# Scores two key tiles ahead of the values in the last attention block

## The diff under test

In `attention(gb)`, which makes the list of a block's steps, the scores of block 7 are put two steps ahead of the values; in the other blocks they stay one step ahead. The waits of the instructions and the banks are worked out as before.

```diff
         whole = 4 * sum(weight)
-        out, spent, passed = [("score", gb, 0, 0)], 0.0, 0.0
+        steps = [(h, kt) for h in range(4) for kt in range(nkt)]
+        ahead = 2 if gb == LAST else 1
+        out, spent, passed = [("score", gb) + st for st in steps[:ahead]], 0.0, 0.0
         work = list(work)
         for h in range(4):
             for kt in range(nkt):
-                if kt + 1 < nkt:
-                    out += [("score", gb, h, kt + 1)]
-                elif h < 3:
-                    out += [("score", gb, h + 1, 0)]
+                n = h * nkt + kt + ahead
+                out += [("score", gb) + st for st in steps[n:n + 1]]
                 out += [("value", gb, h, kt)]
```

## The computation

```python
def block(i):
    qi = lax.dynamic_slice_in_dim(q, i * Q_BLOCK, Q_BLOCK, axis=3)
    s = jnp.einsum('bhcqd,bhckd->bhcqk', qi, k).astype(jnp.float32)
    s = jnp.where(mask, s, jnp.finfo(jnp.float32).min)
    p = jax.nn.softmax(s, axis=-1)
    a = (p[:, :, 0] - lam * p[:, :, 1]).astype(v.dtype)
    return jnp.einsum('bhqk,bhke->bhqe', a, v)
...
o = _rmsnorm(o, subln_g) * (1.0 - lam_init)
...
mix = jnp.concatenate([attn_out, sgu_out], axis=-1) @ w_o[l]
x = _layernorm(ALPHA * x + gate1 * mix, ln1_g[l], ln1_b[l])
h2 = x * (1.0 + scale2) + shift2
ffn = _swiglu(h2, w_gate[l], w_up[l], w_down[l])
x = _layernorm(ALPHA * x + gate2 * ffn, ln2_g[l], ln2_b[l])
```

## Baseline

| | |
|---|---|
| median of 3 runs | 1976.71 us (1973.96 to 2224.19) |
| the profiled execution's own time | 1978.21 us |
| its span, slowest core (core 3) | 1977.2 us |
| spans of the 8 cores | 1964.1 to 1977.2 us |
| TensorE matmul busy | 1747.3 us (88%) |
| VectorE busy | 924.3 us (47%) |
| ScalarE busy | 654.9 us (33%) |
| mean granted TensorE clock, core 3 | 0.969 |
| first to last exponential of the last block | 881.9 to 975.9 us |
| exponentials in the last block | 64, median 1.024 us |

### Its profile

One profiled execution on the slowest core, in us unless ns is written; L12 is line 12 of the kernel. 1 busy time (PEld: TensorE's weight loads), 2 busy tenths in 40 slices (PEclk: granted clock), 3 DMA queues, 4 the chain that ended last, 5 costly groups with the idle time before them and its releaser, 6 DMA issues.

```text
span 1977.2 us, 28612 instructions; the slowest of 8 cores (1964.1 to 1977.2 us)
## 1 busy us (share of the span) xinstructions
PE 1747.3 (88%) x10464; PEld 865.6 (44%) x10464; DVE 924.3 (47%) x1878; ACT 654.9 (33%) x1029; POOL 222.2 (11%) x208
## 2 busy tenths in 40 slices
PE   0679788987898888988669999999999999999998
PEld 0344344444443444444334444444444444444443
DVE  1226265763547685764562442615334261532515
ACT  0244446566653456656511111111111111111110
POOL 1203111110111111122220000100000010000001
PEclk9989889999999999999979999999999999999999
DMA  9967511111102111019199120302102020110201
GB/s 188 187 120 86 86 65 44 65 44 65 44 30 97 66 65 64 33 58 146 48 199 190 44 85 12 117 1 75 54 26 103 11 96 22 65 64 11 96 1 64
DMA packets 89052, 145.21 MB, mean 73 GB/s; under 512 B 22099, under 2 KB 59219, under 8 KB 88918
## 3 DMA queue, kind: packets, MB, share of 16 engines
q1 hardware_dynamic: 31670, 106.16, 15.7%
q0 software_dynamic: 57248, 37.23, 14.7%
HBM read 147.04 MB, written 33.55 MB: 91 GB/s over the span
## 4 chain that ended last, share of the span: by engine, by line
PE 71%; DVE 11%; issue 6%; ACT 5%; DMA 4%; POOL 2%; another core or an unknown queue 0%; DVEq 0%; ACTq 0%; POOLq 0%; SPq 0%
PE pair L625 15%; PE pair L620 15%; PE bank L637 15%; PE pair L447 5%; PE bank L544 4%; ACT P L754 3%; DMA kT<-ada_w 3%; PE pair L522 3%; PE pair L490 3%; PE bank L447 3%; PE bank L490 2%; PE bank L585 1%; DVE small L901 1%; DVE osb L986 1%; DVE xbuf L896 1%
## 5 line engine op out<-in xcount | busy, mean ns | idle before, releaser
L754 ACT ACTIVATE P<-pair 128x1024 bf16<-128x1024 f32 (+1 forms) x320 | 285.5, 897 | 229.0 <-PE pair L527 137.8
L620 PE MATMUL pair<-h2T,wg_sb 128*128 128x512 bf16 x1408 | 333.3, 380 | 4.3 <-DVE ytmp L888 4.3
L625 PE MATMUL pair<-h2T,wu_sb 128*128 128x512 bf16 x1408 | 333.6, 380 | 0.0
L1082 DVE TENSOR_TENSOR gT<-pair,sg 128x512 bf16<-128x512 f32 x176 | 121.0, 691 | 440.8 <-PE pair L625 440.8
L637 PE MATMUL bank<-wd_sb,gT 128*128 128x512 bf16 x1408 | 308.6, 379 | 0.0
L811 ACT ACTIVATE sg<-pair 128x512 f32<-128x512 f32 x176 | 105.2, 598 | 557.8 <-PE pair L620 557.8
L620 PEld LDWEIGHTS pair<-h2T,wg_sb 128*128 128x128 bf16 x1408 | 137.8, 98 | 170.9 <-issue 5.2
L625 PEld LDWEIGHTS pair<-h2T,wu_sb 128*128 128x128 bf16 x1408 | 138.1, 98 | 167.2 <-issue 1.9
L637 PEld LDWEIGHTS bank<-wd_sb,gT 128*128 128x128 bf16 x1408 | 137.8, 98 | 159.8
L544 PE MATMUL bank<-V,P 128*128 128x129 bf16 x2176 | 183.3, 225 | 9.9 <-ACT P L754 9.1
L447 PE MATMUL pair<-w_in_sb,hT 128*128 128x512 bf16 x672 | 169.5, 390 | 22.7 <-DVE rtmp L938 16.0
(11 more groups left out here) (156 smaller groups left out, 1760.9 us busy)
## 6 DMA issues: line engine op xcount, KB each, us to landing
xbuf<-x SPq DMA_DIRECT2D x64, 512.0 KB, 5.3
y<-xbuf SPq DMA_DIRECT2D x32, 512.0 KB, 2.7
xt<-y SPq DMA_DIRECT2D x32, 512.0 KB, 4.6
xr<-y SPq DMA_DIRECT2D x32, 512.0 KB, 3.6
y<-xr SPq DMA_DIRECT2D x32, 512.0 KB, 2.7
wg_sb<-w_gate POOLq DMA_DIRECT2D x11, 512.0 KB, 17.2
wu_sb<-w_up POOLq DMA_DIRECT2D x11, 512.0 KB, 20.2
wd_sb<-w_down POOLq DMA_DIRECT2D x11, 512.0 KB, 37.3
```

Of the source, the lines that this page charges most:

```text
L620: mm = pe.matmul(banks[bg][:, :], wg[f // 2][:, kc, (f % 2) * 128:(f % 2 + 1) * 128], h2T[:, kc, :], start=(kc == 0), stop=(kc == 7))
L625: mm = pe.matmul(banks[bu][:, :], wu[f // 2][:, kc, (f % 2) * 128:(f % 2 + 1) * 128], h2T[:, kc, :], start=(kc == 0), stop=(kc == 7))
L754: a = act.activation(out=Pt[n % 3][:, :, q0:512], in_=pairs[pair_of(gb, kt)][:, :, q0:512], func=AF.Exp, scale=0.125)
L1082: i = v.tensor_tensor(out=gT[:, f, :], in0=banks[2 * (f % 2) + 1][:, :], in1=sg[f % 2][:], op=ALU.mult)
```

## Timing with the edit

The edit hardly moved the run time (-0.21%).

Timed in turns on the same chips, 20 runs each, the changed kernel took 1972.97 us (median, 1970.58 to 2194.39) and the kernel before 1978.62 us (1973.96 to 2224.19). The ratio is 0.9979, with a 95% interval of 0.9972 to 0.9987: 4.2 us (2.6 to 5.5) less, 0.21%. The times above 2000 us are runs in which a die ran at a lower clock; the ratio leaves them out, and is therefore the better measure than the two medians, which lie 5.65 us apart.

A forecast was written before the change was run, and what follows sets the result against it. TensorE is held up by exponential waits, but VectorE's 15 us chain bounds part of each head. Three heads' 2.0 us plus the first's 2.8 made 4.8, counted as 4: 1972.5 us, 8 times in 10 between 1967 and 1979.

The forecast's parts named there:

- the sum: Last block's attention: 2.0 us from three heads plus 2.8 us from the head without a preceding transpose, together 4.8 us.
- What bounds the block: Last block's attention, projection tile's end to next head's transpose: 15 us of VectorE work; TensorE's saved waits return there.
- The first head: Last block's opening head, with no transpose of a previous head's output: the remaining 2.8 us of exponential waits go.
- The other stretches that TensorE paces: Last block, from a transpose to the projection's end (8.3 us): two waits of 0.33 us go, three heads 2.0 us.
- The discount from 4.8 to 4 us: Last block's attention: saving counted as 4 us, as an exponential (1.02 us) is a little longer than score and value.
- The way to the slower side: Last block: denser matmuls draw the throttle; at 0.86 throughout, 9 us lost and 4 won, 1982 us; over 2% slower 0.01.

## Looking back

### Why the prediction was right, and where steps of it missed

The forecast was 1972.5 us and the measured median 1972.97 us; the forecast saving of 4 us was measured as 4.2 us (2.6 to 5.5). The main cause of this small result is that in each head a stretch of 15 us is set by VectorE and took 15.05 us with either order. That part of the mechanism was right. That the number came out so close is partly luck: the removed waits give 3.4 us at an equal clock, where the sum had 4.8 and was cut to 4, and the clock then added 0.5 us on the mean of the cores. The forecast also started from 1976.71 us, the median of three runs, where twenty gave 1978.62.

- **What bounds the block.** The prediction cut the last block's attention in two kinds of stretches. In one, 15 us from the end of an output projection tile to the next transpose, VectorE's LayerNorm, gating and head normalisation set the time, and TensorE's saved waits only come back as longer ones. This held to the hundredth where the clock held: 15.05 us before and after on the core with the rows shown, while TensorE's wait for the gating product rose from 0.83 to 1.90 us. The runs show that it is the main cause of the small result. With looking ahead in these stretches alone the kernel took 1978.94 us against 1979.11 us. With VectorE's chain made shorter in both orders (down to 11.6 us for a stretch) by leaving out most of its columns, these stretches did gain 1.0 to 1.3 us each from the new order, and the last block's attention 7.9 us instead of 3.9 us on the mean of the cores.
- **The first head.** This is the term of the sum that was mis-sized. Forecast were 2.8 us, all that was left of the 9.1 us of waits for the exponential. But 2.05 us of these are one wait, for the first exponential of the block, and it stayed (1.94 us); the other waits of the first head come to 1.1 us. On the cores where TensorE's clock came back as late as before (10.4 us after the start of the block), the head went from 21.5 to 20.3 us, 1.2 us. On the other five cores it went to 18.3 to 18.7 us, the forecast 2.8 us or more, because the full clock came back 3.3 us earlier or was not lost. That gain belongs to the change, but the prediction had no clock in its sum.
- **The other stretches that TensorE paces.** Forecast 0.66 us each, the two waits of 0.33 us; measured 0.73 us (8.31 to 7.58). The prediction did not see that this gain leans on the other stretch: with looking ahead switched on only at the transpose they stayed at 8.33 us, and with it switched on three key tiles earlier, in the stretch that VectorE sets anyway, they were 7.58 us.
- **The discount from 4.8 to 4 us.** The reason given was that the exponential, 1.02 us, is longer than score and value together. No run shows such a loss: at an equal clock the block lost 1.2 + 3 x 0.73 = 3.4 us, slightly more than the waits that could go. The discount only covered a part of what the first head had been given too much. From 3.4 to the 3.9 us of the mean it is the clock, which gave in two places and took in two. It gave 1.1 us on the mean of the cores in the first head, and 0.8 us in the stretch behind the first transpose, where six of eight cores had lost 1.0 us to the lower clock before. It took 0.6 us in the stretches that VectorE sets (on core 0 the third was 15.88 instead of 15.05 us, with scores and values at the lower clock in it) and 0.7 us in those behind a transpose (on core 4, the slowest of the profiled execution, the three took 9.1 us instead of 7.58).
- **The way to the slower side.** The prediction feared that denser matmuls draw the throttle, for up to 9 us. The clock did fall behind the first head, but density was not what brought it down, and in the first head the denser matmuls had it back earlier. On core 3 it was 0.83, 0.91 and 0.91 in three stretches of 20 us where it had been 0.92, 0.99 and 1.00. With VectorE's chain cut the matmuls came denser still (18.9 us busy of 20 against 17.5) and it was 1.00. In the uncut kernel the slow matmuls behind the first head begin within 1.5 us of the end of TensorE's waits for VectorE, which the change had lengthened to 1.9 us in front of the projection, and with the waits they went; that the waits are the cause fits this, but is not shown, as no run changed them alone. Most of the slow matmuls lie in the VectorE stretch, where they cost nothing as long as TensorE would have waited again before the transpose.

The Trainium skill, "Perfetto Trace Analysis", section "Matmuls", advises that independent matmul groups rotate through different PSUM banks so that the evacuation of one overlaps the next group's matmuls; the trace agrees, in that all work beside the attention has one bank here and TensorE waited 4.5 and 2.5 us in the kernel before for VectorE to empty it; no run gave that work a second bank. The Trainium skill, "TensorE: Matmul & The Clock Gate", section "HAM oscillation — how this bites in real kernels", describes waits between bursts of matmuls after which each burst starts at half speed; the trace agrees on the pattern, with waits for VectorE in place of its waits for transfers.

### What to carry to other kernels

Before summing up the waits that a reordering removes, cut the stretch at the points where another engine's chain hands over (here an evicted bank and a transpose), and count only those waits that lie outside the chain: of 9.1 us of waits for the exponential 3.4 us came back at an equal clock. Leave out as well a wait that the new order cannot touch, such as the one for the first exponential (2.05 us before, 1.94 after). But don't switch the reordering off inside the chain: the reserve that the paced stretch lives on is laid in there for nothing. And when a change of some microseconds is hidden by the slowest of eight cores, compare the distances between marks on every core; they mostly repeat within 0.02 us where the clock is the same, and a core whose clock differed has to be compared with one of its kind.

### What the hardware showed unexpectedly

- Waits of only 1.9 us for VectorE, each shortly behind one of 0.6 us for an exponential, were followed by a fall of the clock to the lower of its two levels, 1.2 GHz instead of 2.4, in 20 of 24 cases (three on each core of the changed kernel), within 1.5 us. On core 0 of the changed kernel a wait of 1.93 us ended at 927.31 us; the granted clock was 1.00 from 923 to 928 us, where TensorE was busy for 2.48 of 5 us, and 0.66 from 928 to 933 us:

```profile
923.00:928.00 5.00, 2.48 (x24) 1.35 (x22) 4.15 (x8) 3.12 (x4) 1.53 (x1) 1.00 1.22 136
928.00:933.00 5.00, 5.00 (x36) 2.81 (x34) 3.38 (x7) 3.07 (x3) 1.02 (x1) 0.66 0.69 162
```

- Waits at the same place of 0.8 to 1.1 us in the kernel before were followed by a fall on no core: from 941 to 961 us the clock on core 3 was 1.00. The waits in front of its transposes were longer: the first, of 1.66 us, was followed by a fall on six of eight cores (9.3 us from there to the end of the projection instead of 8.3), the later ones, of 1.44 us, on none. But in the kernel that looked ahead only in VectorE's stretches some waits of 1.24 us were followed by a fall too, so the length of one wait does not decide it alone.
- The way back was uneven as well: behind the start of the block the full clock came back after 7.1 us on four cores of the changed kernel and after about 10.4 us on three, in the same program and the same execution; on the eighth it was not lost there.
- So cores that run the same program in the same execution differ by up to 3.4 us in this one block (103.39 to 106.83 us in the changed kernel), by where the clock falls and when it comes back. Why it falls on one core and not on another after the same wait was not settled.
